# Scaling of the delta-rule output moved into the scan's last steps

## The edit

Block 0 of the tokens is chunks 0 and 1, block 1 is chunks 2 and 3. The mean squares, roots, inverses and scaling of block 0 (`mean_squares(0)`, `root(0)`, `inverse_roots(0)`, `scale(0)` to `scale(2)`) stand at earlier places in the scan's loops. In block 1 the squares of the last group go from ScalarE to VectorE, and `o_rest(0)`, a low part, stands behind the inverse and the first scaling.

```diff
--- before.py
+++ after.py
@@ -1696,14 +1696,16 @@
                             last = act.activation(decayed[:, h], state[:, h], ACT.Copy,
                                                   scale=S(f"tot{(c + 1) % 2}", (c + 1) // 2 * GH + h, 1))
                         last.then_inc(c_decayed, 1)
-                    if n == 9:
+                    if n == 7:
                         root(0)
                     act.wait_ge(c_o_mm, n + 1)
                     act.activation(o_tok[r, b, 4 * g:4 * g + 4], bank[r, :].rearrange("p (a d) -> p a d", a=4),
                                    ACT.Copy).then_inc(c_o, 1)
-                    if c % 2 == 0:
+                    if c % 2 == 0 or n == 10:
                         continue
-                    act.wait_ge(c_o, n + 1)
+                    if n == 11:
+                        g = 1
+                    act.wait_ge(c_o, 9 + g + 1 if n == 11 else n + 1)
                     if b:
                         act.wait_ge(o_sqd, 4 * g + 4)
                     for q in range(4):
@@ -2410,15 +2412,22 @@
                     link(dve.reciprocal(S("o_inv", 12 * b, 12), S("o_rms", 12 * b, 12)))
                     dve.wait_ge(c_o, 6 * b + 6)
 
+                def scale(n):
+                    g, b = OUT_STEPS[n]
+                    o = o_tok[:, b, 4 * g:4 * g + 4]
+                    dve.tensor_tensor(o, o, stack(S("o_inv", b * GH + 4 * g, 4), GD), ALU.mult).then_inc(o_scaled, 1)
+
                 for n in range(2, len(SCAN) + 2):
                     values(n - 2)
                     if n < len(SCAN):
                         residual(n)
                     states(n - 2)
-                    if n == 9:
+                    if n == 7:
                         mean_squares(0)
-                    if n == 11:
+                    if n == 8:
                         inverse_roots(0)
+                    if n in (9, 10, 11):
+                        scale(n - 9)
 
                 def o_rest(n):
                     g, b = OUT_STEPS[n]
@@ -2430,11 +2439,6 @@
                         dve.wait_ge(o_split, n + 1)
                         dve.sem_inc(mix_ready, 4)
 
-                def scale(n):
-                    g, b = OUT_STEPS[n]
-                    o = o_tok[:, b, 4 * g:4 * g + 4]
-                    dve.tensor_tensor(o, o, stack(S("o_inv", b * GH + 4 * g, 4), GD), ALU.mult).then_inc(o_scaled, 1)
-
                 def mix(n):
                     g, b = OUT_STEPS[n]
                     dve.wait_ge(o_turned, n + 1)
@@ -2445,14 +2449,16 @@
                                              zs1[:, 4 * g:4 * g + 4, b * P:b * P + P], ALU.mult, ALU.mult).then_inc(o_mixed, 1)
 
                 dve.wait_ge(copied, last_copy["z1"])
-                for n in range(3):
-                    scale(n)
                 mix(0)
+                dve.wait_ge(c_o, 12)
+                for q in range(4):
+                    dve.tensor_tensor_reduce(o_sq[:, 2, q], o_tok[:, 1, 8 + q], o_tok[:, 1, 8 + q], 1.0, 0.0,
+                                             ALU.mult, ALU.add, S("o_rms", GH + 8 + q, 1)).then_inc(o_sqd, 1)
                 mix(1)
                 mean_squares(1)
-                o_rest(0)
                 inverse_roots(1)
                 scale(3)
+                o_rest(0)
                 scale(4)
                 stream("out1", some=(0,))
                 mix(2)
```

## The computation

```python
def step(state, xs):
    u_c, w_c, q_c, k_c, a_c, gl = xs
    v_new = u_c - jnp.einsum('bhcd,bhde->bhce', w_c, state)
    o = jnp.einsum('bhcd,bhde->bhce', q_c, state) + jnp.einsum('bhcs,bhse->bhce', a_c, v_new)
    state = state * jnp.exp(gl)[..., None, None] + jnp.einsum('bhcd,bhce->bhde', k_c, v_new)
    return state, o
...
o = _rms(o) * norm_w.astype(F32) * jax.nn.silu(z.astype(F32).reshape(hd))
y_c = o.reshape(bsz, s, GDN_INNER).astype(h.dtype)
...
return jnp.concatenate([y_c, y_d.astype(h.dtype)], axis=-1) @ w_out
```

## Where the time went without the edit

| | before |
|---|---|
| median of 3 runs | 998.11 us (995.08 to 1000.34) |
| the profiled execution, its own time | 993.48 us |
| its span | 991.7 us |
| TensorE busy (PE) | 952.6 us, 96% |
| VectorE busy (DVE) | 768.6 us, 78% |
| ScalarE busy (ACT) | 609.0 us, 61% |
| chain that ended last, by engine | PE 84%, DVE 6%, DMA 3%, ACT 3% |

### Profiler output for the unedited kernel

How to read it: one execution, slowest core, us unless ns; L and a number is a source line. 1 busy time by engine, 2 the same in 40 slices (tenths; PEclk the granted TensorE clock), 3 DMA queues, 4 the chain that set the end, 5 groups by cost and what they waited for, 6 DMA issues and landing times.

```text
span 991.7 us, 24365 instructions
## 1 busy us (share of the span) xinstructions
PE 952.6 (96%) x8577; PEld 882.8 (89%) x8577; DVE 768.6 (78%) x1609; ACT 609.0 (61%) x1364; POOL 19.3 (2%) x20
## 2 busy tenths in 40 slices
PE   4999999989999999999999989999999999999997
PEld 3999988967899999888999989889897799999886
DVE  1688646687788888888888889886779788888965
ACT  2666666675776666446666676764564576666544
POOL 0000000000000000000000000113000000000000
PEclk8999999999999999999999999999999999999999
DMA  9856683638755555893576644232217666555553
GB/s 345 309 181 218 240 354 129 234 132 297 287 199 180 180 189 176 296 339 125 171 250 218 208 163 172 72 100 95 65 58 280 215 239 198 178 190 175 189 188 128
DMA packets 56467, 197.38 MB, mean 199 GB/s; under 512 B 6275, under 2 KB 8483, under 8 KB 56268
## 3 DMA queue, kind: packets, MB, share of 16 engines
q1 hardware_dynamic: 56396, 196.41, 57.2%
HBM read 195.30 MB, written 1.09 MB: 198 GB/s over the span
## 4 chain that ended last, share of the span: by engine, by line
PE 84%; DVE 6%; DMA 3%; ACT 3%; issue 2%; SPq 1%; DVEq 0%; ACTq 0%
PE proj L611 58%; PE acc L611 25%; DMA raw<-in_w_stream 2%; DVE w_lo L1820 1%; DMA ada_long<-in_ada_stream 1%; SPq L472 1%; ACT w_hi L1331 1%; DVE yn L1993 0%; DVE x L2000 0%; DVE conv L1896 0%; PE acc L944 0%; DVE scores L2065 0%; ACT zs L1566 0%; PE acc L1057 0%; DVE o_t L2443 0%
## 5 line engine op out<-in xcount | busy, mean ns | idle before, releaser
L1820 DVE TENSOR_TENSOR w_lo<-raw,w_hi 128x512 fp32r<-128x512 f32 x522 | 354.1, 685 | 66.6 <-ACT w_hi L1331 64.8
L611 PE MATMUL proj<-h_hi,w_hi 128*128 128x256 f32 x1384 | 394.7, 285 | 1.5 <-DVE w_lo L1820 1.1
L1331 ACT ACTIVATE w_hi<-raw 128x512 fp32r<-128x512 f32 x522 | 322.7, 624 | 119.3 <-PE acc L611 96.3
L611 PE MATMUL proj<-h_hi,w_lo 128*128 128x256 f32 x1384 | 392.6, 284 | 0.0
L611 PE MATMUL proj<-h_lo,w_hi 128*128 128x256 f32 x1384 | 392.6, 284 | 0.0
L611 PEld LDWEIGHTS proj<-h_hi,w_hi 128*128 128x128 f32 x1384 | 266.3, 192 | 2.6 <-ACT h_hi L1480 1.2
L611 PEld LDWEIGHTS proj<-h_lo,w_hi 128*128 128x128 f32 x1384 | 266.5, 193 | 0.3
L611 PEld LDWEIGHTS proj<-h_hi,w_lo 128*128 128x128 f32 x1384 | 266.3, 192 | 0.0
L611 PE MATMUL acc<-w_hi,a_hi 128*128 128x512 f32 x304 | 121.1, 398 | 3.5 <-DVE w_lo L1820 3.5
L611 PE MATMUL acc<-w_lo,a_hi 128*128 128x512 f32 x304 | 118.7, 390 | 0.0
L611 PE MATMUL acc<-w_hi,a_lo 128*128 128x512 f32 x304 | 118.5, 390 | 0.0
(11 more groups left out here) (339 smaller groups left out, 1144.3 us busy)
## 6 DMA issues: line engine op xcount, KB each, us to landing
raw<-in_w_stream SPq DMA_DIRECT2D x264, 512.0 KB, 3.4
ada_long<-in_ada_stream SPq DMA_DIRECT2D x44, 512.0 KB, 6.8
ada_first<-in_ada_stream SPq DMA_DIRECT2D x24, 512.0 KB, 5.0
ada_mid<-in_ada_stream SPq DMA_DIRECT2D x8, 512.0 KB, 7.6
ada_ssd<-in_ada_stream SPq DMA_DIRECT2D x8, 512.0 KB, 5.0
ada_out<-in_ada_stream SPq DMA_DIRECT2D x8, 512.0 KB, 5.6
ada_ssd<-in_ada_stream SPq DMA_DIRECT2D x8, 256.0 KB, 12.1
bias<-bias_scratch SPq DMA_DIRECT2D x2, 1024.0 KB, 5.9
```

Source lines behind the costliest of these rows:

```text
L611: return pe.matmul(out, a, b, start=start, stop=stop, skip_group_check=True)
L1331: act.activation(hi, src, ACT.Copy).then_inc(w_rounded, 1)
L1820: dve.tensor_tensor(lo, src, hi.bitcast(F32), ALU.subtract).then_inc(w_split, 1)
```

## Measured

About level: a run takes 0.45% more time than it did.

The changed kernel took 1000.91 us (median of 22 runs, 999.29 to 1006.02), the kernel before 996.76 us in the same session (22 runs, 993.48 to 1000.76). The ratio is 1.0045, with a 95% interval of 1.0035 to 1.0056: slower by 0.45%, about 4.5 us (the medians differ by 4.15 us).

The account below looks back on a forecast made before the run. The prediction took the scan's nearly slackless hand-offs between TensorE, VectorE and ScalarE as the bound, and VectorE's queue behind it. Scan 4.9 us later, tail 0.5 us gained: 998.1 + 4.9 - 0.5 = 1002.5 us, range 999.0 to 1005.0 us.

Parts of the forecast that it names:

- The first wait: In the scan, VectorE's first-block mean squares behind step 5's state wait for ScalarE's last squares, delaying v_new: 3.1 us lost.
- The second wait: One scan step later, the inverse waits for ScalarE's root behind step 6's copy; next v_new about 1.0 us later again.
- the three scalings of the first block: In the scan's last steps, 0.63 us each: one fits an idle stretch, two cost some 0.4 us each.
- The second block's reciprocal: Behind the scan: comes some 0.8 us earlier relative to the scan's end; the low part takes most back.
- The four squares on VectorE: Behind the scan: VectorE's own four squares cost an estimated 1 us.
- Behind the scan 0.5 us were to come back: Tail behind the scan: 0.5 us gained, from the earlier reciprocal less what the low part takes back.
- The way to the faster side: Early waits met in time, scan keeps its length, only shortened tail counts: about 996.5 us; faster by over 0.5% 0.03.

## Review

### Why the prediction was right, and which of its terms were off

The forecast was 0.44% slower (998.1 + 4.9 - 0.5 = 1002.5 us). Measured were 1000.91 us against 996.76 us, a ratio of 1.0045 (1.0035 to 1.0056). The median of before was itself 1.35 us lower over 22 runs than over the first three, so the time came out lower than forecast and the difference as forecast.

The main cause: VectorE works its queue in order, and the change put two small instructions into it ahead of data that ScalarE could not have ready. The mean squares of the first block stood 3.66 us for ScalarE's squares, the reciprocal 1.01 us for its root, and TensorE, waiting for the v_new behind them, idled 2.67 and 1.06 us. With both instructions one scan step later and all else of the change kept, the kernel took 996.82 us against 996.48 us before (ratio 1.0004, 0.9990 to 1.0019). With the early places of mean squares, root and inverse alone, put into the kernel before, it took 1000.74 us (1.0046, 1.0028 to 1.0063), of which a part may be a lower TensorE clock (mean 0.9911 over its seven runs). With the changes behind the scan alone (squares shared with VectorE, low part moved) it took 995.28 us (1.0004, 0.9982 to 1.0026). Both instructions were always moved together; how the loss divides between the two waits is read from the trace. A lower clock isn't the cause in the changed kernel: its mean granted clock over 22 runs was 0.9938, that of 24 runs of the kernel before 0.9932.

Point by point:

- The first wait was to cost 3.1 us, because the squares ended at 726.38 us in the old trace and nothing let them come sooner. Measured: 2.98 us between the v_new of steps 5 and 6.
- The second wait, for a root that stands behind an output copy, was to cost about 1.0 us. Measured: 1.06 us.
- Of the three scalings of the first block, now in the scan's last steps, one was to fit into an idle stretch and the other two were to cost 0.4 us each. Measured: 0.42, -0.01 and 0.47 us. The scan ended 4.90 us later, forecast 4.9 us.
- The second block's reciprocal was to come 0.8 us earlier against the end of the scan. That term was too small: it came 4.90 - 3.76 = 1.14 us earlier. Nearly all of it comes from sharing the squares: with the changes behind the scan alone the reciprocal came 1.03 us earlier, so the scalings taken out of this part added some 0.11 us. The four squares on VectorE, estimated at 1 us, took 748.20 - 747.36 = 0.84 us.
- Behind the scan 0.5 us were to come back. Measured: 4.90 - 4.38 = 0.52 us. That this fits is in part luck: the low part, now ahead of the second scaling, took 0.60 us, and 0.8 us less 0.60 us would have left 0.2 us; the 1.14 us measured less 0.60 us leave 0.54 us. The 1.90 us of scalings taken out bought so little because VectorE then waited 2.12 us for the transposes, which TensorE began at 745.91 us, behind its last products of the scan (744.02 us, 1.96 us long).
- The way to the faster side, that the early waits are met in time, needed squares that were there when VectorE asked. They were 3.66 us away. Its price of 996.5 us does not add up from the forecast's terms either (998.1 - 0.5 = 997.6 us), and with the two instructions one step later, where the longest wait for ScalarE's squares or root in the scan was 0.18 us, the kernel was not faster: the inverse and the scalings still made the scan 1.27 us longer.

The delay could not be made good later: from the output projection on, the two traces run in step to within 0.1 us for the next 200 us (4.38 us apart at its start, 4.32 us at the last long run of TensorE).

### What to carry to other kernels

Before an instruction is moved up in an in-order queue, look in the trace for the moment when its last operand is written, and compare it with the end of the instruction that would then stand ahead: here 726.38 us against 722.74 us, a wait of 3.64 us. Take off what the engine idled there anyway, here 0.76 us ahead of the next v_new: that leaves 2.88 us, where 2.98 us were lost, two thirds of the 4.38 us. A small instruction (0.17 us) that waits costs what it holds up; one step further down the same instruction waited only 0.18 us. Work taken off an engine that next has to wait for another engine (here 1.90 us, followed by a wait of 2.12 us) returns only what that wait leaves, here about 0.1 us.

### What the runs showed of the hardware that was not expected

The same idle time of TensorE had different consequences. In the profiled run of the changed kernel it idled 2.67 us for the v_new behind the mean squares and went on at full granted clock (1.00 from 731 to 736 us, its first sixteen matmuls in 1.09 us). In the profiled run of the kernel before with only the first block's mean squares, root and inverse at the early places it idled the same 2.67 us, and from 729 to 732 us the granted clock was 0.50, the level of 1.2 GHz: the sixteen matmuls took 1.38 us, the solves behind them started 0.21 us apart instead of 0.11 us, and the step lasted 1.10 us longer.

The profile of the changed kernel has such a fall too, ahead of the change. At the head of the scan TensorE waited 1.54 us for v_new in all five kernels profiled, and in this profile alone the clock fell behind that wait. The rows are that of the kernel before, that of the changed kernel, and a window of the changed kernel (its granted clock is the third number from the end):

```profile
706.40 1.09 PE L611 MATMUL acc<-v_new,k_tok 128*64 128x128 f32 x16 [1.54 <-DVE v_new L2377]
...
708.65 1.57 PE L611 MATMUL acc<-v_new,k_tok 128*64 128x128 f32 x16 [1.54 <-DVE v_new L2379]
...
710.00:712.00 2.00, 2.00 (x23) 2.00 (x21) 0.86 (x3) 0.95 (x4) 0.00 (x0) 0.50 0.60 209
```

From there to step 5's v_new the kernel before took 720.09 - 706.40 = 13.69 us and the changed one 723.90 - 708.65 = 15.25 us; the three other kernels took 13.69 to 13.70 us. These 1.56 us are a part of the 3.81 us by which its profile was late at step 5.

The Trainium skill (TensorE: Matmul & The Clock Gate, "What's actually happening") says that the number of matmuls at the slow clock when a kernel starts differs from run to run of one kernel. Here the same waits within a kernel differed in what followed them, and one profiled execution of each can't say how often either falls. So a wait of a few microseconds on a TensorE that is otherwise almost always busy may cost more than its length, and a single profile may not show it. A stretch of two traces that is to be compared should be looked at for its granted clock first.
